# Two DVE instructions per head pair become four tensor-with-scalar ones, and the normalised tile's copies move ahead of the next tile's normalisation

**Profile.** One profiled execution on the slowest core, in us unless ns is written; L12 is line 12 of the kernel. 1 busy time (PEld: TensorE's weight loads), 2 busy tenths in 40 slices (PEclk: granted clock), 3 DMA queues, 4 the chain that ended last, 5 costly groups with the idle time before them and its releaser, 6 DMA issues.

```text
span 1789.3 us, 17066 instructions
## 1 busy us (share of the span) xinstructions
PE 1404.6 (79%) x6124; PEld 597.8 (33%) x6124; DVE 381.0 (21%) x825; ACT 308.5 (17%) x563; POOL 346.2 (19%) x436
## 2 busy tenths in 40 slices
PE   3999968994888888888886299795788888888883
PEld 1433345543222222222222245453222232222221
DVE  1101488245000000000000513734100000000001
ACT  2102255210111111101110303521111101111110
POOL 2405153000111111111111233510111111111111
PEclk9999999996898889889898699896799989989997
DMA  9687710154799999999993801107599999999991
GB/s 331 249 323 292 268 58 3 48 223 162 287 406 418 408 405 419 418 414 421 419 385 148 311 0 39 56 30 323 215 402 413 416 400 417 415 412 398 414 409 74
DMA packets 96377, 521.05 MB, mean 291 GB/s; under 512 B 15372, under 2 KB 25864, under 8 KB 40272
## 3 DMA queue, kind: packets, MB, share of 16 engines
q1 hardware_dynamic: 80240, 500.19, 69.4%
q0 software_dynamic: 11904, 17.20, 2.8%
q10 hardware_dynamic: 4192, 3.11, 0.6%
HBM read 520.62 MB, written 21.30 MB: 303 GB/s over the span
## 4 chain that ended last, share of the span: by engine, by line
PE 71%; DVE 13%; issue 5%; DMA 5%; ACT 4%; POOL 0%; ACTq 0%; POOLq 0%; SPq 0%; DVEq 0%
PE ps L797 25%; PE ps L809 17%; PE ps L538 5%; PE ps L535 5%; PE ps L721 4%; DMA wt<-in_ada_w 3%; PE ps L790 3%; ACT ar L1072 2%; PE ps L803 2%; PE ps L489 2%; DVE ar L1544 2%; DVE ar L1547 2%; PE ps L601 1%; DVE wt L1284 1%; PE ps L755 1%
## 5 line engine op out<-in xcount | busy, mean ns | idle before, releaser
L797 PE MATMUL ps<-wt,ar 128*64 128x512 f32 x2080 | 462.9, 598 | 2.1 <-ACT ar L1066 2.1
L809 PE MATMUL ps<-wt,ar 128*64 128x512 f32 x1040 | 311.3, 754 | 36.9 <-DVE ar L1547 36.9
L797 PEld LDWEIGHTS ps<-wt,ar 128*64 128x64 f32 x2080 | 153.0, 138 | 300.8 <-issue 298.6
L1543 DVE TENSOR_TENSOR ar<-ar,ps 64x256 f32<-64x256 f32 x65 | 27.5, 423 | 906.2 <-ACT ar L1072 906.2
L809 PEld LDWEIGHTS ps<-wt,ar 128*64 128x64 f32 x1040 | 87.8, 169 | 216.5 <-issue 199.6
L1714 POOL COPY idsc<-ids 128x1 uint32 (+1 forms) x64 | 11.7, 183 | 753.0 <-ACT ar L1069 753.0
L803 PE MATMUL ps<-cf,ar 128*128 128x128 f32 x130 | 34.5, 350 | 145.9 <-DVE ar L1544 145.9
L538 PE MATMUL ps<-ar,wt 128*128 128x512 f32 (+1 forms) x320 | 119.5, 531 | 2.4 <-DVE ar L1173 2.4
L1066 ACT ACTIVATE ar<-ps 128x512 f32<-128x512 f32 x65 | 38.8, 597 | 478.7 <-PE ps L790 478.7
L1069 ACT ACTIVATE ar<-ps 128x512 f32<-128x512 f32 x65 | 38.8, 597 | 451.0 <-PE ps L809 451.0
L535 PE MATMUL ps<-wt,ar 128*128 128x512 f32 x224 | 97.8, 594 | 0.0
(11 more groups left out here) (270 smaller groups left out, 1168.3 us busy)
## 6 DMA issues: line engine op xcount, KB each, us to landing
wt<-in_expert_w_gate SPq DMA_DIRECT2D x65, 2048.0 KB, 10.4
wt<-in_expert_w_up SPq DMA_DIRECT2D x65, 2048.0 KB, 15.1
wt<-in_expert_w_down SPq DMA_DIRECT2D x65, 2048.0 KB, 12.5
wt<-in_ada_w SPq DMA_DIRECT2D x42, 1024.0 KB, 7.1
wt<-in_w_in SPq DMA_DIRECT2D x10, 1024.0 KB, 16.7
wt<-in_w_in SPq DMA_DIRECT2D x4, 2048.0 KB, 15.8
wt<-in_w_out SPq DMA_DIRECT2D x2, 4096.0 KB, 12.9
ar<-in_ada_w SPq DMA_DIRECT2D x6, 1024.0 KB, 17.0
```

The source lines that it names most:

```text
L797: ins = mm(ps[64 * u:64 * u + 64, q, :], hs[:, q, k % 4, 64 * (k // 4):64 * (k // 4) + 64], wt[:, w0 + u * 4096 + k * 512:w0 + u * 4096 + ...
L809: ins = mm(ps[64 * u:64 * u + 64, 4 + q, :], hidT[:, 2 * (j % 2) + j // 2, :], wt[:, w0 + 8192 + j * D + u * 512:w0 + 8192 + j * D + (u + ...
```

**Old kernel.**

| what | value |
|---|---|
| time, median of 3 (lowest to highest) | 1787.98 us (1787.22 to 1792.05) |
| profiled execution: time, span | 1791.14 us, 1789.3 us |
| TensorE matmul busy | 1404.6 us (79%) |
| DVE busy | 381.0 us (21%), 825 instructions |
| ACT busy | 308.5 us (17%) |
| POOL busy | 346.2 us (19%) |
| granted TensorE clock, mean | 0.902 |

**Task.**

```python
# attention with a sink logit per head, 8 heads of 64
p = jax.nn.softmax(jnp.concatenate([s_loc, s_ctx, sink_l], axis=-1), axis=-1)
...
# output projection, residual, second normalisation, router
x = x + g1 * (mix @ w_out[l])
h2 = modulate(x, norm2_g[l], sh2, sc2)        # rms_norm(x) * (1 + scale) + shift
x = x + g2 * hier_moe(h2, router_group_w[l], ..., expert_w_gate[l], ...)
```

**Change tried.** The bias of the exponentials of a pair was one `scalar_tensor_tensor` on 128x2; it is now two `tensor_scalar` on 128x1, with `nsink` of the head as the second scalar, and ACT waits for each head's own. The sum of denominator and sink term was one `tensor_tensor` on 128x2; it is now two `tensor_scalar` on 128x1. In the second normalisation, the copies of the transposed tile n-1 (`evac_h2(n - 1)`) stood behind the normalisation of tile n on both DVE and ACT; on DVE they now stand between the residual of tile n and its normalisation, on ACT in front of the square of tile n.

```diff
-        s_mn = layered("s_mn", 16)
+        s_mn = layered("s_mn", 32)
...
 def exponentials(i, t, h):                                  # ACT
-    act.wait_ge(s_mn.h, s_mn.at(l, i + 1))
     ...
     for odd in range(2):
+        act.wait_ge(s_mn.h, s_mn.at(l, 2 * i + odd + 1))
         A(esk[:, h + odd:h + odd + 1], ...)
         A(prob[i % 2][odd][:, 0:n], ...)
...
 for n, t in enumerate(QTL[l]):                              # ACT
+    if n:
+        evac_h2(n - 1)
     act.wait_ge(s_x1.h, s_x1.at(l, 2 * n + 2))
     A(tok[:, t, :], x[:, t, :], ACT.Square, accum_out=ss[:, t:t + 1]).then_inc(s_ss2.h, 1)
     act.wait_ge(s_var2.h, s_var2.at(l, n + 1))
     A(rs[:, t:t + 1], ss[:, t:t + 1], ACT.Sqrt).then_inc(s_sq2.h, 1)
-    if n:
-        evac_h2(n - 1)
...
 def rowmax(i, t, h):                                        # DVE
-    V.scalar_tensor_tensor(out=mneg[:, b, h:h + 2], in0=mx[:, h:h + 2], scalar=-HD ** -0.5, in1=nsink[:, h:h + 2],
-                           op0=ALU.mult, op1=ALU.min).then_inc(s_mn.h, 1)
+    for o in (h, h + 1):
+        V.tensor_scalar(mneg[:, b, o:o + 1], mx[:, o:o + 1], -HD ** -0.5, nsink[:, o:o + 1], ALU.mult, ALU.min).then_inc(s_mn.h, 1)
...
 def inverse(i, t, h):                                       # DVE
-    link(V.tensor_tensor(d, d, esk[:, h:h + 2], ALU.add))
+    for o in (h, h + 1):
+        ins = V.tensor_scalar(den[:, b, o:o + 1], den[:, b, o:o + 1], esk[:, o:o + 1], None, ALU.add)
+    link(ins)
...
 for n, t in enumerate(QTL[l]):                              # DVE
     ...                                                     # residual of tile n
+    if n:
+        evac_h2(n - 1)
     ...                                                     # normalisation of tile n
     V.tensor_tensor(tok[:, t, :], tok[:, t, :], row[2][t // 2], ALU.add).then_inc(s_h2.h, 1)
-    if n:
-        evac_h2(n - 1)
```

**Outcome.** Change in run time: -0.57%.

The changed kernel takes 1782.25 us (median of 15 runs, 1771.38 to 1789.40). The kernel before, run beside it, took 1792.05 us (15 runs, 1786.19 to 1797.15), which is 4 us above the three runs given ahead. The ratio is 0.9943, 95% interval 0.9926 to 0.9961: 10.2 us faster, between 7.0 and 13.3 us.

What follows compares the result with a forecast made beforehand. Both edits were taken to lie on the chain that sets the end. From 1788.0 us, 7.8 us for the copies and 4 us net for the small instructions gave 1776 us, range 1768 to 1786; faster by over 0.3% had 0.75.

Steps and rivals of the forecast that it cites:

- the copies: End of normalisations, both layers: tile n-1's copy moved ahead of the last normalisation saves 4.0 us in layer 0, together 7.8.
- passes through the expert loops whole: Expert loops behind both places load weights as their matmuls proceed, so a gain ahead of them should reach the end whole.
- The waits of the small instructions: Attention loops, 24 pairs: bias loses 10.8 us and denominator 4.2 us beside POOL; one tensor input should remove these waits.
- The rivals: Attention loops: 128x1 tensor_scalars held one after the other cost 15 us, kernel at 1795 us; slower was given 0.06.
- A milder form of this: Attention loops: milder holding, with first heads' exponentials released early, leaves about 1784 us; within 0.3% was given 0.19.
- what the added instructions cost: Attention loops: two more instructions per pair at about 0.08 us each, 3.8 us against the 15.0 us.
- The waits that return at the diagonal: Attention loops: waits come back at the diagonal's tensor_scalar, which POOL holds too (2.28 us for two); no total given.
- 15.0 us of waits: Attention loops: time the bias and denominator instructions lose beside POOL over 24 pairs, expected to go with one tensor input.
- the net of 4 us: Attention loops: gain put on the small instructions after added instructions, returned waits and DVE slack are set against 15.0 us.
- the slack: DVE has slack in places, above all in layer 1, which lessens the small instructions' gain; no size given.

**Why the prediction was right, and which term was off.**

The forecast was 1776 us, 12.0 us below the 1788.0 us then known. Measured were 1782.25 us against 1792.05 us beside it: 10.2 us faster (7.0 to 13.3), inside the range. The time lies 6 us above the point forecast. Some 4 us of that are the kernel before, which ran at 1792.05 us beside the changed one and not at 1788.0; the other 2 us are a gain that came out smaller than 12.0.

**Main cause: the copies.** Forecast: TensorE issues the logits of tile n-1 ahead of the transposes of tile n, so a copy behind the normalisation keeps both back; moved ahead it saves 4.0 us in layer 0 and as much in layer 1 (the forecast's sum took 7.8 us for the two, where twice 4.0 is 8.0). That was so. From the transposes of the last but one tile to the end of the logits, layer 0 took 16.56 us before (407.17 to 423.73) and 12.55 us after (413.10 to 425.65). The rows, first before, then after:

```profile
407.17 1.04 PE L747 MATMUL ps<-cf,ar 128*128 128x128 f32 x8
...
423.73 0.31 DVE L1417 TENSOR_TENSOR ar<-ps,rb 128x144 f32<-128x144 f32 x1 [3.72 <-PE ps L755]
```

```profile
413.10 1.04 PE L747 MATMUL ps<-cf,ar 128*128 128x128 f32 x8
...
425.65 0.31 DVE L1419 TENSOR_TENSOR ar<-ps,rb 128x144 f32<-128x144 f32 x1 [3.72 <-PE ps L755]
```

In layer 1 the same stretch took 17.54 us before and 13.53 us after. The two profiled kernels with the copies behind the normalisation agree on 16.56 and 17.54 us, and the six with the copies ahead of it on 12.55 and 13.53 us, within 0.01 us, whatever else they changed. With the copies moved and nothing else, the whole kernel was 6.8 us faster (ratio 0.9962, 0.9949 to 0.9976, which is 4.3 to 9.1 us), so the forecast that such a gain passes through the expert loops whole agrees with the whole time. In the profile of before, the row of the logits in layer 1 named the copy as what ended a 6.5 us wait, and DVE had room for the 0.68 us copy while it waited for ACT's square.

**The waits of the small instructions.** Forecast: the two-input instructions on two elements per partition are held while POOL works, and with one tensor input they are not, if one element per partition is small enough. That was so: all 48 bias instructions took 202 to 216 ns, where the 24 of before had taken up to 2.1 us. Of the 48, 26 began and ended while one POOL instruction ran; of the 24 of before, none did. A `tensor_scalar` needed both conditions. With two tensor inputs on one element the waits came back (48 instructions, 15.0 us busy against 8.0), and with one tensor input on two elements as well (24 instructions, 17.2 us busy).

It is not the number of elements alone, though. The `reciprocal` of the denominator has one tensor input and two elements per partition, and and in the kernel before none of its 24 took more than 167 ns, though five of them ran wholly inside a POOL instruction. One of these stands right ahead of a pair of the diagonal that took 2.28 us, against 0.48 us when it was not held (POOL's timeline, then DVE's):

```profile
245.44 1.26 POOL L1685 TENSOR_TENSOR ar<-ar 128x512 f32<-128x512 f32 x1
246.66 1.27 POOL L1686 TENSOR_TENSOR ar<-ar 128x512 f32<-128x512 f32 x1
```

```profile
245.53 0.17 DVE L1282 RECIPROCAL den<-den 128x2 f32<-128x2 f32 x1
245.73 2.28 DVE L1284 TENSOR_SCALAR wt<-cf,den 128x128 f32<-128x128 f32 x2
```

The Trainium skill, page "SBUF — State Buffer", section on the two separate sides, calls the port pair that DVE and GpSimd share an exclusive lock: of a GpSimd instruction and a DVE instruction in a two-port mode, or with two SBUF inputs where the GpSimd one reads SBUF, the one that starts first has the pair for its whole length. The trace agrees: the bias instruction of before began at 241.19 us, 0.51 us into POOL's, and ended at 243.04, POOL's at 243.03. The page "VectorE: DVE Perf Modes" of the Trainium skill, section "What auto-detection actually checks", has the two-port mode engage for one source and a destination in SBUF whose outermost non-unit dimensions are both even or equal. The 128x2 tensor_scalar, held for 1.68 and 2.31 us, agrees with it; the 128x1 one, which has no dimension above one within a partition, was never held.

**The rivals.** That two tensor_scalar in a row would be held one after the other, and the kernel would end at 1795 us, rested on the diagonal's 128x128 tensor_scalar being held. That one still is (23.0 us busy for 48), but its shape does not stand for one element per partition. A milder form of this, some holds left and an early release of the first head, was to give 1784 us. The measured 1782.25 us lies nearer to that than to 1776, but the holds that it rests on did not occur: not one of the 48 bias instructions was held. As a gain, 10.2 us is nearer to the 12 us of the forecast than to the 4 us of this form.

**The mis-sized term: what the added instructions cost.** The forecast priced them at 0.08 us each, 3.8 us for two more per pair, from how closely instructions follow one another elsewhere. The bias took 0.08 us of DVE's time before the next instruction began when it was not held, and 0.25 us as two (245.90 to 246.15 us in the changed kernel): 0.17 us for the second. For the denominator it is 0.18 and 0.35 us, by medians 0.18 us for the second. So two more instructions for each of 24 pairs cost some 24 x 0.35 = 8.4 us of DVE's time, not 3.8. The waits that return at the diagonal came to 1.7 us (21.3 to 23.0 us busy, one instruction at 3.1 us). Out of 15.0 us of waits that leaves an estimate of 15.0 - 8.4 - 1.7 = 4.9 us. The two loops of the profiled execution were together 4.5 us shorter (5.0 us less in layer 0, 0.5 us more in layer 1). That this is close to the net of 4 us was luck: the cost was put 4.6 us too low, and the returned waits and the slack, which had no number of their own, had been given some 7 us together, where the returned waits took 1.7.

In the whole time this half is not resolved. The small instructions alone gave a ratio of 0.9991 (0.9971 to 1.0010). Two kernels with the copies moved and the bias held gave no clear price of the hold either: the one with two tensor inputs on one element took 1787.56 us, 5.3 us above the changed kernel, and the one with one tensor input on two elements 1781.04 us, no more than the changed kernel. What the profiles show is the loop: 94.2, 95.2 and 96.2 us in three kernels in which neither is held, 96.5 us in one in which the denominator's sum is, 98.4 to 102.4 us in four in which the bias is. Part of that spread goes with TensorE's clock: the kernel before and the one with the copies alone have the same loop, which took 99.3 us at a granted clock of 0.95 and 102.4 us at 0.92.

**What hid it in the trace.** The profiled execution of the changed kernel had 28.3 us for a stretch of products that took 16.9 us before, at a granted clock of 0.53 against 1.00. In six other kernels, one of them with the same loop (95.2 us), the stretch took 16.9 us. So the low clock is no price that the change pays each time. How often the changed kernel pays it, one profile of it does not tell: its mean granted clock over 15 runs is that of the kernel before, but its times spread over 18.0 us, those of the kernel before over 11.0. What sets the low clock off was not tried.

**What to carry to other kernels.**

Look for a short instruction that the in-order queue of an engine keeps behind a long one, while the critical engine waits for the short one: moving it cost nothing here and gave 4 us in each layer. On DVE beside a busy POOL, a `tensor_scalar` of one element per partition passed and one of two elements did not, nor did an instruction with two tensor inputs, while a `reciprocal` of two elements passed: look at how long each small instruction takes beside POOL before rewriting it. Splitting one is worth it only where the waits exceed what the second instruction costs, here 0.17 to 0.18 us each time, and the whole kernel did not show that gain clear of noise. When a profiled execution moves less than the median, compare stage by stage with the granted clock beside each before looking for a cause in the kernel.

**What the runs showed of the hardware that was not expected.**

- A tensor_scalar on 128x1 with a second scalar from memory took 209 ns, more than the two-input instructions on 128x2 when those were not held (medians 162 and 148 ns).
- A held instruction can wait past the end of one POOL instruction. In the kernel before, the denominator's sum waited over three of them, to 295.54 us (DVE's timeline, then POOL's):

```profile
292.75 2.79 DVE L1281 TENSOR_TENSOR den<-den,esk 128x2 f32<-128x2 f32 x1 [0.62 <-ACT wt L988]
```

```profile
292.42 1.07 POOL L1684 TENSOR_TENSOR ar<-ar 128x512 f32<-128x512 f32 x1
293.43 1.07 POOL L1685 TENSOR_TENSOR ar<-ar 128x512 f32<-128x512 f32 x1
294.45 1.06 POOL L1686 TENSOR_TENSOR ar<-ar 128x512 f32<-128x512 f32 x1
```

- The loop of layer 1 has two lengths, about 50 us at a granted clock of 0.95 and about 52.5 us at 0.89, with the same instructions; the kernel before took 49.8 us and the one with the copies alone, whose loop is the same, 52.2 us. That difference alone is half of what the small instructions gain in layer 0.
